# Joining two sums of squares on VectorE before the product of ones in the third norm

## What was changed

For n = 2 alone, VectorE adds the odd sum into the even one once the seventh square is in (`join_sums_dve`), TensorE multiplies two tiles by ones in place of three, and it does so after k tile 5 of the first scaled slab instead of after k tile 4. The other norms keep their order.

```diff
-                    if p == 0 and k == 4:
+                    if p == 0 and k == (5 if n == JOINED else 4):
                         norm_pe(pe, n, None, use)
...
+        JOINED = 2
+        sq_joined = sem("sq_joined")
...
-            for step, (tile, counter, value) in enumerate(((sq_sum[:, 1, :], sq_added, odd), (sq_sum[:, 0, :], sq_added, even),
-                                                           (square[:, 1, :], sq_done, sq_index(n, KT - 1, b) + 1))):
+            seventh = (square[:, 1, :], sq_done, sq_index(n, KT - 1, b) + 1)
+            if n == JOINED:
+                parts = ((sq_sum[:, 0, :], sq_joined, 1), seventh)
+            else:
+                parts = ((sq_sum[:, 1, :], sq_added, odd), (sq_sum[:, 0, :], sq_added, even), seventh)
+            for step, (tile, counter, value) in enumerate(parts):
                 pe.wait_ge(counter, value)
                 for half in ((0, 1) if b is None else (b,)):
                     last = pe.matmul(mix[1][:, half, 0:HT], ones[:], tile[:, half * HT:(half + 1) * HT],
-                                     start=(step == 0), stop=(step == 2))
+                                     start=(step == 0), stop=(step == len(parts) - 1))
             last.then_inc(sq_summed, 1)
+
+        def join_sums_dve(dve, n):
+
+            dve.wait_ge(sq_added, add_index(n, 6, None) + 1)
+            dve.tensor_tensor(sq_sum[:, 0, :], sq_sum[:, 0, :], sq_sum[:, 1, :], ALU.add).then_inc(sq_joined, 1)
...
                 if k >= 3:
                     square_add(dve, n, k - 1)
+            if n == JOINED:
+                join_sums_dve(dve, n)
             scaled_lo_dve(dve, n, KT - 1)
```

## The computation

```python
def rms_norm(x, w):
    xf = x.astype(jnp.float32)
    y = xf * lax.rsqrt(jnp.mean(xf * xf, axis=-1, keepdims=True) + EPS)
    return (y * w.astype(jnp.float32)).astype(x.dtype)

def trunk_layer(x, mod, s0_ret, s0_hg, use_rope, lp):
    ...
    x = x + 0.5 * g1 * swiglu(modulate(rms_norm(x, nw[0]), sh1, sc1), lp['ffn1_w13'], lp['ffn1_w2'])
    mix, s_ret, s_hg = mixer(modulate(rms_norm(x, nw[1]), sh2, sc2), s0_ret, s0_hg, use_rope, lp)
    x = x + g2 * mix
    x = x + 0.5 * g3 * swiglu(modulate(rms_norm(x, nw[2]), sh3, sc3), lp['ffn2_w13'], lp['ffn2_w2'])
    return x, s_ret, s_hg
```

## The kernel as it stood

| what | value |
|---|---|
| time, median of 3 runs (lowest, highest) | 1871.93 us (1870.71, 1872.43) |
| profiled execution: its own time | 1871.64 us |
| profiled execution: span of the trace | 1869.8 us |
| TensorE (PE) busy | 1834.3 us, 98% |
| VectorE (DVE) busy | 1353.0 us, 72% |
| ScalarE (ACT) busy | 716.9 us, 38% |
| GpSimd (POOL) busy | 399.4 us, 21% |
| chain of waits: share of PE | 91% |

### One profiled run, no edit

One profiled execution on the slowest core, in us unless ns is written; L12 is line 12 of the kernel. 1 busy time (PEld: TensorE's weight loads), 2 busy tenths in 40 slices (PEclk: granted clock), 3 DMA queues, 4 the chain that ended last, 5 costly groups with the idle time before them and its releaser, 6 DMA issues.

```text
span 1869.8 us, 32246 instructions
## 1 busy us (share of the span) xinstructions
PE 1834.3 (98%) x12590; PEld 1800.8 (96%) x12590; DVE 1353.0 (72%) x2118; ACT 716.9 (38%) x1091; POOL 399.4 (21%) x210
## 2 busy tenths in 40 slices
PE   5999999999999999999999999999999999999997
PEld 1999999999999999999999999999999999999997
DVE  5778899885698888888856555654658778826855
ACT  3224432442276666666642224000124144403432
POOL 0450010005200000000035433565552600050010
PEclk9999999999999999999999999999999999999999
DMA  8333225221221111112142221333321422221311
GB/s 311 120 128 132 78 99 208 70 101 57 80 70 63 39 62 53 57 62 70 40 151 89 103 82 62 125 124 140 119 68 68 158 102 88 83 83 65 125 46 68
DMA packets 50455, 179.73 MB, mean 96 GB/s; under 512 B 6960, under 2 KB 11696, under 8 KB 45872
## 3 DMA queue, kind: packets, MB, share of 16 engines
q1 hardware_dynamic: 43776, 168.88, 25.7%
q10 hardware_dynamic: 6576, 9.43, 1.7%
HBM read 170.94 MB, written 4.72 MB: 94 GB/s over the span
## 4 chain that ended last, share of the span: by engine, by line
PE 91%; DVE 3%; ACT 3%; issue 1%; DMA 1%; ACTq 0%; SPq 0%; DVEq 0%
PE acc L410 54%; PE acc L1184 12%; PE mix L1184 9%; PE mix L1836 4%; PE acc L443 3%; PE acc L1992 2%; PE mix L513 1%; ACT x_norm L1388 1%; PE mix L1868 1%; PE mix L2202 1%; PE mix L1855 1%; PE mix L2186 1%; DMA ada_head<-ada_scale_dram 1%; PE mix L1863 0%; PE mix L2197 0%
## 5 line engine op out<-in xcount | busy, mean ns | idle before, releaser
L384 POOL TENSOR_SCALAR w_hi<-raw 128x1024 fp32r<-128x1024 f32 x103 | 131.0, 1272 | 1392.9 <-PE acc L410 737.7
L410 PE MATMUL acc<-h_hi,w_hi 128*128 128x320 f32 x1568 | 370.3, 318 | 5.3 <-DVE h_lo L718 4.4
L410 PE MATMUL acc<-h_hi,w_lo 128*128 128x320 f32 x1568 | 359.8, 310 | 0.0
L410 PE MATMUL acc<-h_lo,w_hi 128*128 128x320 f32 x1568 | 359.4, 310 | 0.0
L386 POOL TENSOR_TENSOR w_lo<-raw,w_hi 128x1024 fp32r<-128x1024 f32 x103 | 269.5, 2617 | 8.6
L410 PEld LDWEIGHTS acc<-h_hi,w_hi 128*128 128x128 f32 x1568 | 261.1, 190 | 8.5 <-issue 5.2
L410 PEld LDWEIGHTS acc<-h_hi,w_lo 128*128 128x128 f32 x1568 | 264.9, 189 | 0.0
L410 PEld LDWEIGHTS acc<-h_lo,w_hi 128*128 128x128 f32 x1568 | 264.8, 189 | 0.0
L410 PE MATMUL acc<-u_hi,w_hi 128*128 128x320 f32 x704 | 163.8, 310 | 1.9 <-DVE w_lo L400 1.0
L410 PE MATMUL acc<-u_hi,w_lo 128*128 128x320 f32 x704 | 163.5, 310 | 0.0
L410 PE MATMUL acc<-u_lo,w_hi 128*128 128x320 f32 x704 | 163.4, 310 | 0.0
(11 more groups left out here) (329 smaller groups left out, 3787.1 us busy)
## 6 DMA issues: line engine op xcount, KB each, us to landing
raw<-w_dram SPq DMA_DIRECT2D x176, 512.0 KB, 3.7
pair_raw<-wp_dram SPq DMA_DIRECT2D x32, 1024.0 KB, 4.8
ada_raw<-ada_dram SPq DMA_DIRECT2D x56, 512.0 KB, 4.3
ada_head<-ada_scale_dram SPq DMA_DIRECT2D x8, 512.0 KB, 15.2
ada_head<-ada_shift_dram SPq DMA_DIRECT2D x8, 512.0 KB, 15.4
x<-x_dram SPq DMA_DIRECT2D x2, 1280.0 KB, 9.4
ret_swap<-pre ACTq DMA_DIRECT2D x32, 80.0 KB, 4.0
y_dram<-x SPq DMA_DIRECT2D x16, 160.0 KB, 1.9
```

Of the source, the lines that this page charges most:

```text
L384: pool.tensor_scalar(w_hi[:, slot, :], raw[:, slot, :], 1.0, 1.0, ALU.mult, ALU.mult).then_inc(hi_done, 1)
L410: last = pe.matmul(acc[g][:, b, 0:HT], w[:, s, k * P:(k + 1) * P], tile[:, b * HT:(b + 1) * HT], start=(k == 0 and n == 0), stop=(k == k_t ...
```

## A guess before measuring

The prediction took TensorE to bound the kernel around the third norm: 1871.9 us, less 0.2 us of direct gain, plus a 2.8 us wait for the last normalised tile, gives 1874.5 us, range 1871.0 to 1875.8 us.

## On the chip

New time over old: 1.002, so close to no change.

The changed kernel takes 1875.34 us (median of 18 runs, 1873.19 to 1878.83) against 1871.92 us (18 runs, 1870.08 to 1874.12) of the kernel before: a ratio of 1.002, with a 95% interval of 1.0014 to 1.0027. It is slower by 2.6 to 5.1 us. The span of the profiled execution is 1871.8 us, against 1869.8 us.

The account below looks back on a forecast made before the run.

Parts of the forecast that it names:

- The tile of products that is removed is mostly eaten by the wait for the joined one: At the third norm: one tile less saves 1.08 us, TensorE waits 0.6 to 0.9 us, leaving 0.1 to 0.4 us.
- The norm's result comes 0.6 to 0.8 us later: At the third norm: the result was forecast to come 0.6 to 0.8 us later than in the kernel before.
- VectorE carries that delay to the last normalised tile, where the slack was 1.3 us: After the third norm: VectorE, nearly without a gap, ended that tile at 1449.75; TensorE wants it at 1451.0, slack 1.3 us.
- VectorE and GpSimd exclude each other and alternate there: Near the last normalised tile: one more pair of GpSimd rows holds that tile to about 1453.8 us.
- TensorE then waits 2.8 us and nothing gives it back: At the last normalised tile: TensorE waits 2.8 us, and later work cannot give that back.
- The sum, 1874.5 us: Whole kernel: 1871.9 - 0.2 + 2.8 = 1874.5 us.
- The strongest way to no loss: Near the last normalised tile: VectorE's queued pieces precede GpSimd, or the delay is absorbed; direct gain only, 1871.7 us.
- within 0.2%: Whole kernel: the case that its time stays within 0.2% of the kernel before, chance 0.80.
- slower by over 0.2%: Whole kernel: the case that it is over 0.2% slower than the kernel before, chance 0.17.
- the wait for the joined tile: At the third norm: rival in the experiments, that TensorE's wait for this tile is the loss; no chance given.

## Afterwards

### Why the prediction was right

The main cause of the outcome, 1875.34 us against 1871.92 us, is a wait of TensorE of 2.65 us for the last normalised tile, because VectorE, late against TensorE, had its last two tiles held by GpSimd's weight splits. With those splits held back until that tile was written, and nothing else of the change touched, the kernel took 1870.91 us and the wait was gone.

- *The tile of products that is removed is mostly eaten by the wait for the joined one.* This held. TensorE stood still 0.73 us for the join (0.6 to 0.9 us was forecast), and it came to the normalised slabs 0.17 us sooner than before (0.1 to 0.4 us was forecast). The forecast's own terms do not give that range: 1.08 us for the tile less 0.6 to 0.9 us is 0.2 to 0.5 us. By the starts of TensorE's rows the tile was worth 1.00 us and the products of ones began 0.88 us late, which leaves 0.12 us.
- *The norm's result comes 0.6 to 0.8 us later.* This held: 0.75 us, counted from the last residual addition. From the forecast's terms (0.89 us for the later place, plus the wait, less 1.08 us) it would be 0.4 to 0.7 us; with the measured ones, 0.89 + 0.88 - 1.00 = 0.77 us.
- *VectorE carries that delay to the last normalised tile, where the slack was 1.3 us.* This held, with one thing that the forecast left unsaid. (In the kernel before that tile was written at 1449.75 us, and by the timeline TensorE began on it at 1450.87 us, so the slack was 1.1 us.) What counts is the delay against TensorE, which also sets GpSimd's start: 0.75 + 0.17 = 0.92 us. With the join alone, the product of ones left at its old place, the norm's result was as late, but TensorE had waited 1.6 us along with it; there was no wait for the tile, and the kernel took 1872.61 us. With the eighth square multiplied first the norm's result was 0.2 us early, but TensorE was 1.14 us early, and the wait for the tile was there. The order at the collision says it most plainly: VectorE began the seventh tile 0.34 us before GpSimd's first split in the kernel before and with the join alone, and 0.58 to 0.59 us after it in the three kernels that lost 2.65 us.
- *VectorE and GpSimd exclude each other and alternate there.* This held. The last two tiles took 7.9 us, each of the held pieces ending soon after a GpSimd row, with GpSimd getting in between two pieces of VectorE that follow each other. The Trainium skill's page "SBUF — State Buffer", section "Who interferes with whom", says that a VectorE instruction with two inputs in SBUF contends with a GpSimd instruction that reads SBUF. The Trainium skill's page "SBUF — State Buffer", section "SBUF: two separate sides", says that whichever of the two starts first gets the shared ports for its whole instruction and the other is blocked. The trace agrees: the tile, made from two SBUF inputs, is held, while the multiplication behind it, which reads PSUM (`u_full<-acc,rstd`), took its usual 0.81 us beside a GpSimd row in the kernel before:

```profile
1449.74 0.81 DVE L769 TENSOR_TENSOR u_full<-acc,rstd 128x640 f32<-128x640 f32 x1
1449.17 1.49 POOL L384 TENSOR_SCALAR w_hi<-raw 128x1024 fp32r<-128x1024 f32 x1
```

- *TensorE then waits 2.8 us and nothing gives it back.* This held. TensorE stood still 2.65 us, and the product that needed the tile began 2.81 us late. From the last residual addition to the end of the span the profiled execution of before took 456.7 us and that of after 459.5 us, 2.8 us more, so nothing gave the wait back.
- *The sum, 1874.5 us.* The forecast loss of 2.6 us is 0.8 us short of that of the medians, 3.4 us, and equal to the lower end of what the interval leaves open (2.6 to 5.1 us). The profiled execution of the changed kernel, at 1873.6 us one of its faster ones, accounts for 2.8 us. What the rest is was not shown for the changed kernel; a cause that two sibling kernels show is in the last section. The forecast range, 1871.0 to 1875.8 us, ended 0.5 us above the measured median, less than what the sum left out, so that the median lies inside it is in part luck. The medians differ by 0.18%, with an interval from 0.14 to 0.27%, so the runs do not settle between "within 0.2%" (given 0.80) and "slower by over 0.2%" (given 0.17).

The strongest way to no loss, that VectorE's pieces get in ahead of GpSimd, did not happen on its own; it is what holding GpSimd back brought about.

Of the rivals, the wait for the joined tile is ruled out twice. With the eighth square multiplied first that wait was gone and the wait of 2.65 us stayed, at 1874.62 us; with the product only moved and no join at all the wait of 2.65 us was there too, at 1877.32 us. So the later place of the product brought the loss, not the join.

### What to carry to other kernels

Moving work between engines moves their order against each other, and the price can appear far from the edit: here 0.9 us of lateness met a third engine's weight splits 30 us later and became 2.65 us. Before a producer is delayed, follow its result to the last consumer, take the slack there, and look at which rows of an engine that excludes it begin in that slack. Where such a collision is found, try holding back the engine that has time to spare: GpSimd idled 28 us before its split, and one wait put ahead of that split was enough here. Making the late engine faster instead was not tried.

### What the runs showed of the hardware

The kernel with the product only moved and the one with the eighth square first lost about 1.5 us more behind the wait for the tile than the changed kernel did behind the same wait. From TensorE's first normalised product to the end of the span their profiled executions took 429.7 us each, against 428.2 us in the changed kernel and 425.2 us in the kernel before. After the wait their granted TensorE clock fell. The view by stretches of the kernel with the eighth square first, start and end, then length, busy time and number of instructions of PE, PEld, DVE, ACT and POOL, granted clock, share and rate of the DMA:

```profile
1448.14:1449.64 1.50, 1.35 (x10) 1.09 (x8) 1.50 (x3) 0.00 (x0) 1.42 (x2) 1.00 0.54 147
1449.64:1451.14 1.50, 0.00 (x0) 0.00 (x0) 1.50 (x1) 0.00 (x0) 1.50 (x1) 1.00 1.01 391
1451.14:1452.64 1.50, 0.49 (x3) 0.50 (x4) 1.50 (x3) 0.00 (x0) 0.40 (x1) 1.00 1.02 360
1452.64:1454.14 1.50, 1.50 (x11) 1.50 (x10) 1.26 (x3) 0.10 (x1) 0.00 (x0) 0.85 1.00 399
1454.14:1455.64 1.50, 1.50 (x8) 1.50 (x7) 0.83 (x1) 1.48 (x2) 0.00 (x0) 0.50 0.24 98
1455.64:1457.14 1.50, 1.50 (x7) 1.50 (x7) 0.00 (x0) 1.15 (x2) 0.00 (x0) 0.51 0.01 3
1457.14:1458.64 1.50, 1.50 (x12) 1.50 (x11) 0.00 (x0) 0.00 (x0) 0.00 (x0) 1.00 0.00 0
```

TensorE stood still from 1449.5 to 1452.14 us, ran again, and then had 0.50 of its clock, 1.2 in place of 2.4 GHz, for some 3 us, with 7 to 8 matmuls in 1.5 us instead of 12. The timeline of the same kernel shows the price:

```profile
1452.85 0.46 PE L410 MATMUL acc<-h_hi,w_lo 128*128 128x320 f32 x2
1453.15 0.46 PE L410 MATMUL acc<-h_hi,w_hi 128*128 128x320 f32 x2
...
1454.30 0.73 PE L410 MATMUL acc<-h_hi,w_hi 128*128 128x320 f32 x2
1454.83 0.73 PE L410 MATMUL acc<-h_lo,w_hi 128*128 128x320 f32 x2
```

A pair of matmuls starts every 0.53 us instead of every 0.30 us, and six pairs or so at 0.23 us each make about 1.4 us. The kernel with the product only moved shows the same after the same wait, which accounts for more than half of the 2.7 us by which it missed its expectation.

The rest was lost ahead of the edited place: its last residual addition came 1.25 us later than in the kernel before (1414.38 against 1413.13 us). At 970 us, in the mixer, which the edit does not touch and where nearly all of this arose, TensorE stood still 2.06 us, where in the kernel before it stood still 1.60 us, and then had half its clock there too. The view by stretches of the kernel with the product only moved:

```profile
969.00:970.50 1.50, 0.60 (x4) 0.60 (x5) 1.50 (x4) 1.43 (x3) 0.96 (x1) 0.90 0.00 0
970.50:972.00 1.50, 1.50 (x9) 1.50 (x9) 1.50 (x6) 0.00 (x0) 0.00 (x0) 0.50 0.61 101
972.00:973.50 1.50, 1.50 (x9) 1.50 (x9) 1.50 (x3) 0.00 (x0) 0.00 (x0) 0.50 0.93 333
```

The kernel with the join alone shows the same at that place after a standstill of 2.27 us; the four other profiled executions, with 1.24 to 1.60 us there, kept a granted clock of 1.00.

The profiled execution of the changed kernel has the wait of 2.65 us and a granted clock of 1.00 behind it, so a wait of this length is followed by the fall in some executions and not in others. Among the 18 runs of the changed kernel the three with the lowest mean granted clock (0.994) took 1877.3 to 1878.8 us and the three with the highest (0.997 and 0.998) 1873.2 to 1874.0 us. But the kernel before, which has no such wait, shows the same relation: of its 29 runs the three at 0.995 took 1873.3 to 1874.6 us and the eight at 0.997 and 0.998 1869.6 to 1871.4 us. So the mean clock does not tell at which place it fell. That a fall behind the wait puts the median of the changed kernel 0.8 us above the sum is possible, but not shown: no profile of that kernel caught one there.
